# An adaLN hybrid layer (RG-LRU and sparse attention) on 8 cores: x in blocks, other orders of loads and small products, the compressed keys' root by square root

**Profile.** The page is one execution under the profiler, slowest core; times in us unless marked ns, Lnnn a source line. Parts: engine busy times, 40 slices in busy tenths (PEclk is TensorE's granted clock), DMA queues, the critical chain, the costliest instruction groups (busy, mean ns, idle before and its releaser), DMA issues.

```text
span 140.3 us, 2162 instructions; the slowest of 8 cores (140.0 to 140.8 us)
## 1 busy us (share of the span) xinstructions
PE 119.8 (85%) x776; PEld 83.6 (60%) x776; DVE 108.7 (77%) x267; ACT 79.9 (57%) x150; POOL 9.3 (7%) x22
## 2 busy tenths in 40 slices
PE   2700419999999999999999999999999998997990
PEld 1100408788888888888875656566556575664660
DVE  5849876899978996999999961993459999794262
ACT  4298353486559648500115699588994993518200
POOL 6400000000000000000000000000077000000000
PEclk9999999999999999999999999999999999999998
DMA  2999999999999999999999400899999999800002
GB/s 50 216 298 317 294 311 342 341 331 317 332 321 342 347 347 329 326 335 366 327 336 322 184 19 0 341 318 318 304 322 332 339 253 319 301 7 0 5 0 75
DMA packets 6699, 36.07 MB, mean 257 GB/s; under 512 B 929, under 2 KB 1313, under 8 KB 3490
## 3 DMA queue, kind: packets, MB, share of 16 engines
q1 hardware_dynamic: 6530, 35.81, 78.9%
q10 hardware_dynamic: 160, 0.13, 0.3%
HBM read 35.68 MB, written 0.26 MB: 256 GB/s over the span
## 4 chain that ended last, share of the span: by engine, by line
PE 57%; DVE 17%; ACT 9%; DMA 7%; issue 6%; SPq 1%; DVEq 0%; ACTq 0%
PE ps L864 25%; DMA xt<-x_rows 7%; PE ps L883 4%; PE ps L884 4%; PE ps L891 4%; PE ps L1027 4%; DVE sc_sb L742 3%; DVE sc_sb L732 3%; PE ps L914 3%; PE ps L925 3%; DVE lru_h L747 2%; PE ps L938 2%; PE ps L846 2%; PE ps L905 2%; ACT lru_c L428 1%
## 5 line engine op out<-in xcount | busy, mean ns | idle before, releaser
L864 PE MATMUL ps<-h_hl,a_hi 128*128 128x512 f32 x96 | 26.0, 412 | 0.0
L581 DVE CUSTOM_DVE_ANT_0 ada_w<-ada_w,c_b,cols_sb 128x1024 f32<-128x1024 f32 x16 | 19.9, 1283 | 4.8 <-DMA ada_w<-ada 4.7
L864 PEld LDWEIGHTS ps<-h_hl,a_hi 128*128 128x128 f32 x96 | 18.4, 197 | 3.6
L846 PE MATMUL ps<-ident,xt 128*128 128x128 f32 x32 | 6.0, 330 | 12.8 <-DVE xt L569 9.7
L846 PEld LDWEIGHTS ps<-ident,xt 128*128 128x128 f32 x32 | 4.8, 171 | 15.4 <-issue 11.3
L344 ACT ACTIVATE a_hi<-a_raw 128x768 fp32r<-128x768 f32 x8 | 6.8, 845 | 11.7 <-PE ps L864 9.3
L864 PE MATMUL ps<-h_hl,a_lo 128*128 128x512 f32 x48 | 13.1, 412 | 0.0
L883 PE MATMUL ps<-kv_hi,h_hl 128*128 128x512 f32 x32 | 12.6, 393 | 0.0
L884 PE MATMUL ps<-kv_hi,h_hl 128*128 128x512 f32 x32 | 12.5, 389 | 0.0
L318 POOL TENSOR_TENSOR lru_c<-lru_c,lru_h 128x512 f32<-128x512 f32 x4 | 5.4, 1378 | 96.8 <-ACT lru_c L428 96.8
L864 PEld LDWEIGHTS ps<-h_hl,a_lo 128*128 128x128 f32 x48 | 9.8, 205 | 2.3
(11 more groups left out here) (204 smaller groups left out, 228.6 us busy)
## 6 DMA issues: line engine op xcount, KB each, us to landing
ada_w<-ada SPq DMA_DIRECT2D x7, 1024.0 KB, 15.3
w<-w SPq DMA_DIRECT2D x2, 2048.0 KB, 30.7
gate_w<-gate_w SPq DMA_DIRECT2D x4, 1024.0 KB, 14.4
out_w<-w_o SPq DMA_DIRECT2D x4, 1024.0 KB, 20.4
a_raw<-w_a SPq DMA_DIRECT2D x8, 384.0 KB, 12.5
q_w<-w_q SPq DMA_DIRECT2D x2, 1072.0 KB, 22.2
xt<-x_rows SPq DMA_DIRECT2D x4, 512.0 KB, 7.6
kv_raw<-w_kv SPq DMA_DIRECT2D x2, 1024.0 KB, 17.1
```

Of the source, the lines that this page charges most:

```text
L581: v.tensor_tensor_reduce(out=r[:, part], in0=r[:, part], in1=c_b[:], scale=0.5, scalar=b_col[:, part, k:k + 1], op0=ALU.mult, op1=ALU.add, ...
L846: last = flip(bank(B_T[k % 2])[:, t * P:(t + 1) * P], xt[:, t, k * P:(k + 1) * P], ident[:])
L864: return mm(dst, w[k % A_HL][:, m * P:(m + 1) * P], h[:, k, :], start=start, stop=stop)
```

**Old kernel.**

| | us |
|---|---|
| time, median of 3 | 142.69 (142.66 to 142.99) |
| the profiled execution | 142.63 |
| its span, slowest core | 140.8 (cores 140.0 to 140.8) |
| granted TensorE clock, mean by core | 0.995 to 1.0 |
| busy PE / DVE / ACT | 119.8 / 108.7 / 79.9 |
| chain that ended last | PE 57%, DVE 17%, ACT 9%, DMA 7%, issue 6% |
| bytes moved | 36.07 MB, mean 257 GB/s |

**Reference program.**

```python
mod = silu(c) @ w_ada + b_ada                      # [1, 3*1024]
shift, scale, gate = split(mod, 3)
h = rms_norm(x, norm_g) * (1 + scale) + shift      # x: [512, 1024]
proj = h @ w_in       # x_lru, z_lru, q, k/v_cmp, k/v_slc, k/v_win, gate_logits, z_nsa
h_lru = rg_lru(causal_conv4(x_lru), ...)           # scan over 512 tokens, 512 channels
y_lru = rms_norm(h_lru, g_out_lru) * silu(z_lru)
qh = rms_norm(q, g_q)                              # 8 heads of 64, 2 key heads
kc = rms_norm(compress_blocks(k_cmp), g_k_cmp)     # 31 blocks of 32 tokens, two-layer MLP with gelu
vc = compress_blocks(v_cmp)
ks, kw = rms_norm(k_slc, g_k_slc), rms_norm(k_win, g_k_win)
o = g0 * attn(qh, kc, vc) + g1 * attn(qh, ks, v_slc) + g2 * attn(qh, kw, v_win)   # ALiBi, causal
y_nsa = rms_norm(o, g_out_nsa) * silu(z_nsa)
out = x + gate * (concat(y_lru, y_nsa) @ w_out)
```

**Change tried.** x arrives as four contiguous blocks, and the ada weights of block 0 as two. The load of ada block k is issued ahead of that of `w_a` block k. ScalarE scales the last x tile, and makes the high part of h block 0 directly from PSUM, ahead of h itself; TensorE turns x block 2 after the first six products instead of before them. The scaling of the bias tiles moves to a later place in VectorE's order. For the compressed keys, ScalarE takes a square root between two probability copies, with a table load on either side, and VectorE a reciprocal; their sums and scores lie in two PSUM banks, one for each key head, with the heads alternating. The LRU half of the output projection is one product of 512 columns ahead of the turns of the compressed probabilities. VectorE sums the squares over the four channel blocks, so that TensorE adds them in two products and not in eight. The gate sum comes in two halves behind those turns and behind the compressed values. Gate partials and compressed branch swap PSUM banks.

```diff
...
-    x_rows, x_own = dram("x_rows", [P, T, D]), dram("x_own", [OWN, D])
+    x_rows, x_own = dram("x_rows", [T, P, D]), dram("x_own", [OWN, D])
     c_dram, cols_dram = dram("c_row", [1, D]), dram("cols", [P, COLS])
     bg_dram = dram("b_gate", [1, D])
-    ada, gate_w = dram("ada", [KC, P, 2048]), dram("gate_w", [4, P, 2048])
+    ada_first, ada, gate_w = dram("ada_first", [2, P, D]), dram("ada", [KC - 1, P, 2048]), dram("gate_w", [4, P, 2048])
...
+    y_s = small("y_s", [P, 2, OWN])
...
     B_Z, B_KT, B_QT, B_HID = 5, (6, 7), 2, 4
-    B_S, B_PT, B_O, B_GP, B_CB = (0, 1), (2, 3), 4, 6, 7
-    B_SS, B_OUTL, B_OUTN, B_GATE = 5, 1, (0, 3), 6
+    B_S, B_PT, B_O, B_GP, B_CB = (0, 1), (2, 3), 4, 7, 6
+    B_CS = (5, 6)
+    B_SS, B_OUTL, B_OUTN, B_GATE = 5, 1, (0, 3), 7
...
+        "pt_ready", "y_summed", "o_sq", "o_ss", "root_l", "root_o", "root_set", "yn_ready", "lru_mm", "nsa_mm", "base_ready", "res_ready", "dchain", "pchain")]
...
         for t in range(T):
-            sp.dma_start(xt[:, t, :], x_rows[:, t, :]).then_inc(x_in[t], 16)
+            sp.dma_start(xt[:, t, :], x_rows[t]).then_inc(x_in[t], 16)
         for part in (1, 0):
-            sp.dma_start(ada_w[0][:, part], ada[0][:, part * D:(part + 1) * D]).then_inc(ada0_in[part], 16)
+            sp.dma_start(ada_w[0][:, part], ada_first[part]).then_inc(ada0_in[part], 16)
         for k in range(KC):
+            if k >= ADA_SLOTS:
+                sp.wait_ge(mod_step, 2 * (k - ADA_SLOTS + 1))
+            if k:
+                sp.dma_start(ada_w[k % ADA_SLOTS][:].rearrange("p s n -> p (s n)"), ada[k - 1]).then_inc(ada_in[k % ADA_SLOTS], 16)
...
             sp.dma_start(a_raw[k % A_RAW][:], w_a[k]).then_inc(a_in[k % A_RAW], 16)
-            if k == 0:
-                continue
-            if k >= ADA_SLOTS:
-                sp.wait_ge(mod_step, 2 * (k - ADA_SLOTS + 1))
-            sp.dma_start(ada_w[k % ADA_SLOTS][:].rearrange("p s n -> p (s n)"), ada[k]).then_inc(ada_in[k % ADA_SLOTS], 16)
...
+        act.wait_ge(x_rs, T)
+        sc.activation(xt[:, T - 1, :], xt[:, T - 1, :], ACT.Copy, scale=rs_x[:, T - 1:T]).then_inc(x_ready, 1)
...
                 act.wait_ge(h_lo_ready, k - H_RING + 1)
+            if k == 0:
+                sc.activation(h_hi[:, k, :], bank(B_T[k % 2]), ACT.Identity, bias=mod[:, k, 0:1], scale=s1[:, k:k + 1]).then_inc(h_hi_ready, 1)
             sc.activation(h_f[k % H_RING][:], bank(B_T[k % 2]), ACT.Identity, bias=mod[:, k, 0:1], scale=s1[:, k:k + 1]).then_inc(h_ready, 1)
             act.wait_ge(h_ready, k + 1)
-            sc.activation(h_hi[:, k, :], h_f[k % H_RING][:], ACT.Copy).then_inc(h_hi_ready, 1)
+            if k:
+                sc.activation(h_hi[:, k, :], h_f[k % H_RING][:], ACT.Copy).then_inc(h_hi_ready, 1)
...
         pt_copy(5)
+        sc.activation(root[:, 2:3], eps[:], ACT.Sqrt).then_inc(root_set, 1)
+        act.wait_ge(kc_ss, 1)
+        sc.activation(kc_r[:], ps[:, B_CS[0]:B_CS[1] + 1, 0:CW], ACT.Sqrt, scale=1.0 / HD, bias=eps[:, 0:1]).then_inc(kc_full, 1)
         pt_copy(6)
         pt_copy(7)
+        sc.activation(root[:, 3:4], eps[:], ACT.Exp).then_inc(root_set, 1)
...
             v.reciprocal(rs_x[:, t:t + 1], root[:, t:t + 1]).then_inc(x_rs, 1)
+            if t == T - 1:
+                return
...
             dve.wait_ge(h_hi_ready, k + 1)
+            dve.wait_ge(h_ready, k + 1)
...
         normalise(3)
-        for e in range(2):
-            rows = slice(e * HD, e * HD + HD)
-            v.tensor_scalar(bias0[rows, :], bias0[rows, :], 0.5 ** (e + 1), None, ALU.mult).then_inc(bias_ready, 1)
-            v.tensor_scalar(bias_c[rows, :], bias_c[rows, :], 0.5 ** (e + 1), None, ALU.mult).then_inc(bias_ready, 1)
...
         for b, r in enumerate((Q_GS, Q_GW, Q_GC)):
-            v.scalar_tensor_tensor(out=gk[:, b:b + 1], in0=cols_b[:, Q_GQ:Q_GQ + 1], scalar=SCALE,
+            v.scalar_tensor_tensor(out=gk[:, b:b + 1], in0=cols_b[:, Q_GQ:Q_GQ + 1], scalar=SCALE * (0.5 if b == 2 else 1.0),
...
         v.tensor_copy(c_rep[:], c_silu[:].unsqueeze(2).broadcast_to([P, KC, 32])).then_inc(rep_ready, 1)
+        for e in range(2):
+            rows = slice(e * HD, e * HD + HD)
+            v.tensor_scalar(bias0[rows, :], bias0[rows, :], 0.5 ** (e + 1), None, ALU.mult).then_inc(bias_ready, 1)
+            v.tensor_scalar(bias_c[rows, :], bias_c[rows, :], 0.5 ** (e + 1), None, ALU.mult).then_inc(bias_ready, 1)
...
         lru_scan(1)
-        dve.wait_ge(kc_ss, KV)
-        kc_r2, kc_f2, kc_t2 = [a[:].rearrange("p k n -> p (k n)") for a in (kc_r, kc_f, kc_t)]
-        v.tensor_scalar(kc_r2, bank(B_CB)[:, 0:KV * CW], 4.0 / HD, 4.0 * EPS, ALU.mult, ALU.add).then_inc(kc_full, 1)
-        dve.wait_ge(kc_full, 1)
-        rsqrt(kc_f2, kc_r2, kc_t2)
...
-        dve.wait_ge(cs_mm, KV)
+        dve.wait_ge(kc_full, 1)
+        link(v.reciprocal(kc_f[:], kc_r[:]))
+        dve.wait_ge(cs_mm, 1)
         c_s4 = c_s[:].rearrange("p (k j) n -> p k j n", k=KV)
-        link(v.tensor_tensor(c_s4, bank(B_CB)[:, 384:384 + PAIRS * CW].rearrange("p (k j n) -> p k j n", k=KV, j=2),
+        link(v.tensor_tensor(c_s4, ps[:, B_CS[0]:B_CS[1] + 1, 384:384 + 2 * CW].rearrange("p k (j n) -> p k j n", j=2),
...
         v.tensor_tensor(c_max[:], c_max[:], c_slope[:], ALU.mult).then_inc(cs_sub, 1)
-        dve.wait_ge(gate_mm, 1)
-        dve.wait_ge(bg_in, 32)
-        v.tensor_tensor(g_bc[:], bank(B_GATE), bg_bc[:], ALU.add).then_inc(gate_bc, 1)
+        def y_sum(n):
+            v.tensor_reduce(y_s[:, n, :], y_sq[:, n, :].rearrange("p (c n) -> p n c", c=CT), AX.X, ALU.add).then_inc(y_summed, 1)
+        dve.wait_ge(l_sq, 1)
+        y_sum(0)
...
                         bank(B_O)[:, 0:256].rearrange("p (c n) -> p c n", c=CT), ALU.mult).then_inc(yn_ready, 1)
+        dve.wait_ge(gate_mm, 1)
+        dve.wait_ge(bg_in, 32)
+        v.tensor_tensor(g_bc[:], bank(B_GATE), bg_bc[:], ALU.add).then_inc(gate_bc, 1)
+        dve.wait_ge(o_sq, 1)
+        y_sum(1)
...
             for t in range(T):
+                if k == 0:
+                    pe.wait_ge(x_ready, t + 1)
...
         pe.wait_ge(ident_ready, 1)
-        pe.wait_ge(x_ready, T)
...
             pe.wait_ge(h_hi_ready, k + 1)
-            if k + 2 < KC:
+            if 1 <= k < KC - 2:
...
                 product(m, a_hi, h_hi, start=(k == 0))
+            if k == 0:
+                pe.wait_ge(h_ready, 1)
+                turn_x(2)
...
                 for kv in range(KV):
-                    last = mm(ps[kv * HD:kv * HD + HD, B_O, 0:256], v_sb[:, b, kv, t, :], pt[b][:, kv, t, :], start=(b == 0 and t == 0), stop=False)
-            last.then_inc(pv_done, 1)
+                    mm(ps[kv * HD:kv * HD + HD, B_O, 0:256], v_sb[:, b, kv, t, :], pt[b][:, kv, t, :], start=(b == 0 and t == 0), stop=False)
...
-        def squares_sum(n, c0):
-            for ct in range(CT):
-                for e in range(2):
-                    last = mm(ps[e * OWN:(e + 1) * OWN, B_SS, n:n + 1], y_sq[:, n, ct * OWN:(ct + 1) * OWN], ones[:, 0:1], start=(ct == 0), stop=(ct == CT - 1))
+        def squares_sum(n):
+            pe.wait_ge(y_summed, n + 1)
+            for e in range(2):
+                last = mm(ps[e * OWN:(e + 1) * OWN, B_SS, n:n + 1], y_s[:, n, :], ones[:, 0:1], start=True, stop=True)
             return last
-        def out_project(dst, c0, first, count, at=0):
+        def gate_sum(half):
+            pe.wait_ge(gp_out, 2)
+            for e in range(2):
+                last = mm(ps[e * OWN:(e + 1) * OWN, B_GATE, half * 256:half * 256 + 256], pick[:],
+                          gate_part[:, e * 512 + half * 256:e * 512 + half * 256 + 256], start=True, stop=True)
+            return last
+        def out_project(dst, c0, first, count):
...
                 for e in range(2):
-                    last = mm(ps[e * OWN:(e + 1) * OWN, dst, at:at + count], y[:, c0 + ct, :],
+                    last = mm(ps[e * OWN:(e + 1) * OWN, dst, 0:count], y[:, c0 + ct, :],
...
         pe.wait_ge(kc_ready, 1)
+        pe.wait_ge(z_ready, 2)
         for kv in range(KV):
             rows = slice(kv * HD, kv * HD + HD)
-            if kv == 1:
-                pe.wait_ge(kc_ss, 1)
-            mm(bank(B_CB)[:, kv * CW:(kv + 1) * CW], ones[rows, :], kc_m[rows, :], start=True, stop=True).then_inc(kc_ss, 1)
-            turn(6 + kv)
+            last = mm(bank(B_CS[kv])[:, 0:CW], ones[rows, :], kc_m[rows, :], start=True, stop=True)
+        last.then_inc(kc_ss, 1)
+        turn(6)
+        turn(7)
...
         pe.wait_ge(kc_full, 1)
-        for kv in range(KV):
-            rows = slice(kv * HD, kv * HD + HD)
-            if kv == 1:
-                pe.wait_ge(cs_mm, 1)
-            for j in range(2):
-                dst = bank(B_CB)[:, 384 + (2 * kv + j) * CW:384 + (2 * kv + j + 1) * CW]
-                for n, (qp, kp) in enumerate(((0, 0), (0, 1), (1, 0))):
-                    last = mm(dst, q_st[rows, qp, j, :], kc_st[rows, kp, :], start=(n == 0), stop=(n == 2))
```

(36 more changed lines are left out.)

**After the run.** The edit saved 2.9% of the run time.

| | before | after |
|---|---|---|
| time, median | 142.84 us (142.66 to 143.63, 4 runs) | 138.72 us (138.58 to 139.12, 4 runs) |
| ratio, 95% interval | | 0.9707 (0.9677 to 0.9737) |
| spans of the cores, profiled execution | 140.0 to 140.8 us | 134.6 to 136.8 us |
| mean of the core spans over all executions | 140.0 us | 135.5 us |

The kernel became 4.1 us faster. The prediction said 139.3 us, so 3.4 us. The mean core gained 4.5 us and the slowest one less, since the cores now lie further apart.

The account below looks back on a forecast made before the run. Two stretches set the end: the first waits for the second modulation's weights, in the second TensorE is nearly full. 142.7 - 1.3 (order of issue) - 2.1 (tail) = 139.3 us; range 138.3 to 141.0 us.

Parts of the forecast that it names:

- Root: Compressed keys' root leaves VectorE's chain, 3.05 us from 119.97 us on; little comes back as such, since TensorE is nearly full.
- The table loads: ScalarE's loads around the root fall into its idle 2.18 us before 119.63 us and behind its last probability copy.
- Tail: TensorE's stretch at the end loses 2.0 to 2.4 us, less 0.1 to 0.2 us for the second gate sum: 2.1 us.
- the scores: In TensorE's tail, the serialised compressed scores fall from 1.73 to about 1.1 us.
- the wait ahead of the turns of the compressed probabilities: TensorE's 0.84 us wait ahead of the flips goes, as the full-width LRU projection now fills it.
- the two sums of squares: In TensorE's tail, most of both sums, 0.63 and 0.26 us exposed, goes.
- ahead of the values: TensorE's tail loses 0.3 us ahead of the values.
- the second gate sum: In the tail it delays the projection, which takes 0.1 to 0.2 us off the gain.
- The gate sum: In TensorE's tail, its 1.08 us fills waits for the copy and for y instead of adding.
- the most pessimistic way of the prediction: Ada block 1 lands no earlier; full-width projection delays flips by 1.9 us, a table load exposed: about 143.3 us; slower 0.03.
- First stage: Ada block 1 issued ahead of its 384 KB a block lands earlier; the shift of about 1.3 us should last.
- The small early pieces: Direct high part, ScalarE's scaling of the last x tile, later bias scaling: all before ada block 1 lands, so given nothing.

**Why the prediction was close, and which of its terms were wrong.**

**The main cause.** The kernel became 4.1 us faster (142.84 to 138.72 us, ratio 0.9707), and 2.87 us of it come from the tail, the stretch from the low part of the compressed keys to the last result: 19.41 us before and 16.54 us after, on every core. There TensorE's row had become nearly full, so the gain is mainly the new order of its small products (1.71 us with VectorE's Newton steps kept), and the root taken by ScalarE adds 1.16 us on top. The other 1.2 us come from the first stage (1.6 us on the mean core, whose span fell from 140.0 to 135.5 us), by way of earlier landings and an earlier first product.

**Root: right.** The prediction said that 3.05 us of Newton steps would give little as such, since TensorE is nearly full. With only the root moved, the kernel before took 141.63 us and its tail 18.50 us instead of 19.41; with the Newton steps put back into the changed kernel the tail grew to 17.70 us from 16.54. So 3 us of VectorE's work were worth 0.9 to 1.2 us of the tail, and 1.1 and 0.65 us of the time. The table loads, 1.28 us each, cost nothing that shows in another engine's row, as forecast: they lie where ScalarE was idle and behind its last probability copy. The Trainium skill ("ScalarE: Activation LUTs", What ACT_TABLE_LOAD costs) gives about 1283 ns for the load and about 1380 ns more for a drain, 2.66 us for a switch. The load agrees, 1.28 us. The drain is not seen here: the load starts at 116.43 us, as the copy before it ends, and the next activation starts at 117.73, so the switch took 1.3 us, and the measurement decides.

**Tail: most of the mechanism right, the term too small.** The prediction gave the tail 2.1 us, and 2.87 were measured. Its listed terms, taken in full, come to 2.66 us (0.63 for the scores, 0.84 for the wait ahead of the turns of the compressed probabilities, 0.63 and 0.26 for the two sums of squares, 0.3 ahead of the values); it counted the two sums only for the most part and took off 0.1 to 0.2 us for the second gate sum. The compressed scores went from 1.73 to 0.84 us, where 1.1 was forecast. Twelve products of 64 rows alternate between the key heads there, that is between the lower and upper half of the partitions, where they came in two blocks. The wait between the blocks was short, 0.15 us ahead of the second block's weight loads (123.21 us), so it does not explain the 0.89 us; no run changes the alternation alone. The Trainium skill ("TensorEngine Tiling (Array Packing)", Key Properties) says that different tiles can load weights and multiply in parallel; this halving agrees. Another 0.48 us, not priced at all, came in front of the scores: the two sums of squares of the keys in one group instead of two with a turn between. The gate sum behaved as said, a filler: the values follow the scores after 0.77 us instead of 2.58 (0.89 us of this from the scores, 0.92 us from the gate sum), and the full projection ahead of the turns gives back 0.79 us, where the most pessimistic way of the prediction had 1.9 us. One part went against the forecast. Most of the 0.63 us of the first sum of squares was to come free, but the step from the compressed values to the next projection still takes 1.17 us (1.18 before). A cheaper sum could not shorten it. The projection needs y, and VectorE makes y from the compressed values. Before, on the slowest core:

```profile
131.77 0.65 PE L1104 MATMUL ps<-c_pt,vc 32*64 32x256 f32 x4
...
132.47 0.42 DVE L813 TENSOR_TENSOR y<-z_t,ps 128x256 f32<-128x256 f32 x1 [3.17 <-PE ps L1104]
...
132.95 1.95 PE L1027 MATMUL ps<-out_w,y 128*64 128x256 f32 x16
```

y ends at 132.89 us and the projection starts at 132.95. In the changed kernel y starts at 128.84 us, takes the same 0.42 us, and the projection starts at 129.32. The sum of squares filled this gap before, and half of the gate sum fills it now. Only the second sum gave something, 0.34 us.

**First stage: right in size by luck, wrong in its parts.** The prediction gave the whole 1.3 us to issuing ada block k ahead of `w_a` block k, named a few tenths more for the blocks outside the sum, and gave nothing to the rest. The new order alone took 142.37 us against 142.77: 0.4 us. It did move the second modulation by 2.1 us, more than forecast. What failed is the step from there to the end. The wait for the low part of h, 1.13 us, was read on the slowest core; three others waited 0.31 to 0.54 us and four not at all, 0.3 us in the mean. Once that is gone, the first product sets the stage, and the order hardly moves it (21.3 us in the mean, 21.6 before). The contiguous blocks alone gave 0.7 us (142.06 us), with the first `w_a` block taken up at 16.4 us instead of 18.0; they too remove that wait, so the two gains are not independent. The small early pieces, written off as lying ahead of the landing, are what moved the first product. Without them it starts at 21.2 us and the key projection at 58.2 us in the mean; with them at 18.5 and 56.8 us. They take bias scaling and the last x tile from VectorE's way, so its first modulation starts at 14.6 us instead of 16.3, and they take a copy and the turn of x block 2 from between that and the first product. On the mean core they are worth 0.9 to 1.2 us of span. Which of them gives how much, no run shows. In the time, which the slowest core sets, the one execution shows 0.2 us, so there their worth stays open.

**Where the rest of the early start went.** TensorE starts 3.1 us earlier in the mean, and the key projection 2.25 us; on the latest core of each kernel 1.1 us (59.4 to 58.4 us). In the mean most of the loss is in the first k step, and there it is the turn of x block 2. This turn was done before the first product and now comes after the first six; on the slowest cores it took 0.77 us before (21.13 to 21.90 us) and 0.70 us now (21.27 to 21.97 us). So 0.7 us of the 3.1 us are work moved to the other side of the mark, and the second k step starts 2.4 us earlier.

The slow pace at the start of the stage is nearly the same in both kernels. In the changed kernel, core 5, TensorE took

```profile
17.92 2.92 PE L883 MATMUL ps<-h_hl,a_hi 128*128 128x512 f32 x6 [0.91 <-ACT h_hl L358]
20.65 1.05 PE L866 MATMUL ps<-ident,xt 128*128 128x128 f32 x4
21.35 2.76 PE L883 MATMUL ps<-h_hl,a_lo 128*128 128x512 f32 x6
23.95 1.53 PE L883 MATMUL ps<-h_hl,a_hi 128*128 128x512 f32 x6
```

for groups of six equal products 2.92, 2.76 and then 1.53 us. Over the eight cores the first two groups take 2.93 and 2.19 us in the mean, against 2.83 and 1.98 us before, so this costs the early start 0.3 us at most. The granted clock of this core reads 1.00, the level of 2.4 GHz, in every stretch from 16 to 28 us, so it does not show the slow pace. The Trainium skill ("TensorE: Matmul & The Clock Gate", Wait — 56ns, not 53.3ns?) states 426.7 ns from start to start for 512 columns on a cold array and 215.7 ns on a warm one. From start to start the first six take 2.73 us (455 ns each) and the last six 1.37 us (228 ns each), both some 6% above those two paces. A wait alone does not bring the slow pace back: after the wait of 1.48 us at 45.6 us on the slowest core, six products took 1.63 us.

On the late cores the weights land last now. The slowest core stood for 1.48 us at 45.6 us. With half of the late ada weights not loaded, TensorE did not stop in that stretch, and the kernel took 137.68 us, 1.0 us less. The spread over the cores stayed near 2 us all the same, and the first products lay 1.4 us apart already.

**What to carry to other kernels.**

When a wait is read on the slowest core, read it on all cores before it becomes a term of the sum, and ask what binds next once it is gone: here an earlier landing of 2.1 us was worth 0.4 us, since the first product hardly moved. Before a small product is priced as exposed, look at what the product behind it needs: the first sum of squares only filled a wait for VectorE. Where one engine is nearly full, price a change by the steps of that engine, start to start, and not by the chain's share of the engine that ends it. Two terms can be wrong and still add up, so check the parts by runs that do one alone.

**What the hardware showed that was not expected.**

The same bytes in the same number of packets landed 1.4 to 1.6 us earlier (at 16.4 instead of 18.0 us, and at 21.5 instead of 22.9 us) when x and the first ada weights were contiguous blocks instead of rows with a stride; why is not settled by these runs. A reciprocal of 128x64 took 0.55 us on VectorE where a product of two tiles of that shape took 0.22 us, and one of 128x4 took 0.18 us. The slow pace of TensorE at the start of its products lasted for one group of six on some cores and for nearly two on others in the same execution (on two cores of the kernel before with the new order of loads, second groups of 1.53 and 2.45 us), while the granted clock of core 5 of the changed kernel read 1.00 throughout its slow groups.
